# Linear recurrence: root in its own buffer, a head's closing after the next head's third selection, level factors on VectorE

**Profiler page.** How to read it: one execution, slowest core, us unless ns; L and a number is a source line. 1 busy time by engine, 2 the same in 40 slices (tenths; PEclk the granted TensorE clock), 3 DMA queues, 4 the chain that set the end, 5 groups by cost and what they waited for, 6 DMA issues and landing times. The chain is left out here.

```text
span 2404.7 us, 47436 instructions
## 1 busy us (share of the span) xinstructions
PE 2279.9 (95%) x17886; PEld 1889.8 (79%) x17886; DVE 1245.0 (52%) x1971; ACT 1099.6 (46%) x1874; POOL 726.5 (30%) x810
## 2 busy tenths in 40 slices
PE   7999999999989999999987989999999999999999
PEld 7956666666688999999976979989997676666658
DVE  4134556566443667766666155675212355655552
ACT  4155544554344444545553146664212654445541
POOL 1234322333030223322224314552321532322311
PEclk9999999999999999999987999999999999999999
DMA  4020433434332111111102211111113033434333
GB/s 162 18 76 4 127 111 107 116 100 117 114 113 72 46 55 39 54 55 47 54 21 78 74 45 40 42 46 53 62 36 134 13 92 111 119 97 116 110 106 141
DMA packets 104282, 187.69 MB, mean 78 GB/s; under 512 B 15722, under 2 KB 84332, under 8 KB 102916
## 3 DMA queue, kind: packets, MB, share of 16 engines
q1 hardware_dynamic: 104068, 184.81, 24.6%
HBM read 164.84 MB, written 19.92 MB: 77 GB/s over the span
## 5 line engine op out<-in xcount | busy, mean ns | idle before, releaser
L1617 POOL TENSOR_TENSOR latents_t_lo<-pages_t,latents_t_hi 128x256 fp32r<-128x256 f32 x256 | 187.7, 733 | 551.7 <-ACT latents_t_hi L1858 551.0
L2020 DVE TENSOR_REDUCE sums<-w_uq 128x8 f32<-128x512 f32 x256 | 175.2, 684 | 264.5 <-ACT w_uq L1866 264.2
L1866 ACT ACTIVATE w_uq<-ps 128x512 f32<-128x512 f32 x256 | 152.8, 597 | 211.3 <-PE ps L1702 210.5
L2323 PE MATMUL ps<-src_hi,w_hi 128*128 128x344 f32 x720 | 240.4, 334 | 3.0 <-ACT normed L2479 2.6
L1702 PE MATMUL ps<-w_uk_hi,latents_t_hi 128*128 128x512 f32 x512 | 236.6, 462 | 1.2 <-POOL latents_t_lo L1617 1.2
L2323 PE MATMUL ps<-src_hi,w_lo 128*128 128x344 f32 x720 | 231.6, 322 | 0.0
L2323 PE MATMUL ps<-src_lo,w_hi 128*128 128x344 f32 x720 | 231.4, 321 | 0.0
L1702 PE MATMUL ps<-w_uk_lo,latents_t_hi 128*128 128x512 f32 x512 | 204.0, 398 | 0.0
L1702 PE MATMUL ps<-w_uk_hi,latents_t_lo 128*128 128x512 f32 x512 | 203.6, 398 | 0.0
L1875 ACT ACTIVATE latents<-ps,bias,rq 128x256 f32<-128x256 f32 (+7 forms) x128 | 106.1, 829 | 131.2 <-DVE bias L2034 117.5
L831 PE MATMUL ps<-carried_src,w_hi 128*128 128x344 f32 x816 | 153.4, 324 | 11.5 <-DVE carried_src L887 9.2
(11 more groups left out here) (375 smaller groups left out, 5382.5 us busy)
## 6 DMA issues: line engine op xcount, KB each, us to landing
pages_t<-in_pages_t SPq DMA_DIRECT2D x256, 208.0 KB, 2.6
pages<-in_pages SPq DMA_DIRECT2D x256, 128.0 KB, 2.1
w_slots<-in_w_hgrn SPq DMA_DIRECT2D x30, 512.0 KB, 3.6
w_slots<-in_w_mla_in SPq DMA_DIRECT2D x17, 512.0 KB, 3.6
x_home<-residual SPq DMA_DIRECT2D x2, 4128.0 KB, 14.8
w_slots<-in_w_rg SPq DMA_DIRECT2D x14, 512.0 KB, 3.4
residual<-in_x SPq DMA_DIRECT2D x8, 516.0 KB, 8.6
residual<-in_x SPq DMA_DIRECT2D x1, 4128.0 KB, 13.6
```

What stands on the lines that cost most here:

```text
L1617: nc.gpsimd.tensor_tensor(lat_lo[:, g % DEPTH, :, :].rearrange("p k t -> p (k t)"), ring[:, g % RING, 0:KVL], lat_hi[:, g % DEPTH, :, :].r ...
L1866: nc.scalar.activation(sq[:, g % 2, :], keys(g), ACT.Square).then_inc(squared, 1)
L2020: nc.vector.tensor_reduce(ss[:, b % 2, p, :], sq[:, g % 2, :].rearrange("p (h d) -> p h d", h=H), AX.X, ALU.add).then_inc(ssum, 1)
L2323: mm = nc.tensor.matmul(bank[:, 0:TT], w[:, slot, kk, :], x[:, kk, cols], start=(kk == 0 and m == 0), stop=(kk == KD - 1 and m == 2))
```

**Old kernel.**

- Median of 3 runs: 2405.84 us (2404.24 to 2407.06)
- Profiled execution: 2406.53 us, span 2404.7 us
- Busy in the span: PE 2279.9 us (95%), DVE 1245.0 (52%), ACT 1099.6 (46%), POOL 726.5 (30%)
- 910 to 978 us, one head in the middle (68.00 us): PE 64.79, DVE 45.65, ACT 34.67, POOL 18.69; granted clock 1.00
- 1250 to 1290 us, most of the last head (40.00 us): PE 23.67, DVE 39.23, ACT 20.60, POOL 27.01; granted clock 0.56
- Idle of PE before the level products (L2378), all 8 heads: issue 29.2 us, DVE factor (L2707) 24.6, DVE selection (L2717) 17.1, POOL factor (L2625) 8.6

**Computes.**

```python
def gla_chunk(state, inp):
    q, k, v, g = inp
    bcum = jnp.cumsum(g, axis=2)
    inter = jnp.einsum('bhtk,bhkv->bhtv', q * jnp.exp(bcum), state)
    diff = jnp.where(causal, bcum[:, :, :, None, :] - bcum[:, :, None, :, :], -jnp.inf)
    att = jnp.einsum('bhtk,bhtsk,bhsk->bhts', q, jnp.exp(diff), k)
    o = inter + jnp.einsum('bhts,bhsv->bhtv', att, v)
    blast = bcum[:, :, -1:, :]
    new_state = jnp.exp(blast[:, :, 0, :])[..., None] * state \
        + jnp.einsum('bhsk,bhsv->bhkv', k * jnp.exp(blast - bcum), v)
    return new_state, o

def hgrn_out(o, gate, g_norm, w_out):
    ...
    o = rmsnorm(o.transpose(0, 2, 1, 3), g_norm).reshape(b, s, B_WIDTH).astype(gate.dtype)
    return (o * jax.nn.silu(gate)) @ w_out
```

**Patch.** The squares and roots get a buffer `root` of their own. `finish` of the head before moves from behind the first selection of a head to behind the selection at level 2 (and ahead of the weight split there). The seven lower factors and the factor for the state move from GpSimd to VectorE: each lower factor directly behind the upper one, the state's factor ahead of the last selection. GpSimd keeps the scaling of the sample state, the sample's sum `ns` (it now comes as soon as the outer products are there), and three splits of the output projection's input in the last head.

```diff
-        sqo = z[:, 1, :]
-        rs = z[:, 1, :]
+        rs = sqo = st.sb("root", [P, T])[:, :]
...
-                for l in range(LEVELS):
-                    half = P >> (l + 1)
-                    pool.wait_ge(exped, 17 * h + (2 * l + 2))
-                    if l == 1:
-                        wait(pool, og_done, h)
-                    if l >= 2:
-                        pool.wait_ge(att_summed, 8 * h + l)
-                    nc.gpsimd.tensor_tensor(halves(z[:, l % 2, 0:SEQ], half)[:, :, 0, :],
-                                            halves(dd[:, l % 2, 0:SEQ], half)[:, :, 0, :],
-                                            halves(k[:, 0:SEQ], half)[:, :, 0, :], ALU.mult).then_inc(zp_done, 1)
-                    if is_last(h) and l in (3, 4):
-                        out_lo(l - 3)
-                    if l == 2:
-
-                        pool.wait_ge(outer, 2 * h + 2)
-                        pool.wait_ge(sin_scaled, h + 1)
-                        nc.gpsimd.tensor_tensor(ns[:, :, :], ns[:, :, :], sin[:, :, :], ALU.add) \
-                          .then_inc(ns_done, 1)
-                pool.wait_ge(exped, 17 * h + 15)
-                pool.wait_ge(att_summed, 8 * h + 7)
-                nc.gpsimd.tensor_tensor(z[:, 1, 0:SEQ], dd[:, 1, 0:SEQ], k[:, 0:SEQ], ALU.mult) \
-                  .then_inc(zp_done, 1)
+                if is_last(h):
+                    out_lo(0)
+                    out_lo(1)
+                pool.wait_ge(outer, 2 * h + 2)
+                pool.wait_ge(sin_scaled, h + 1)
+                nc.gpsimd.tensor_tensor(ns[:, :, :], ns[:, :, :], sin[:, :, :], ALU.add) \
+                  .then_inc(ns_done, 1)
...
+                    dve.wait_ge(exped, 17 * h + (2 * l + 2))
+                    dve.wait_ge(k_done, h + 1)
+                    nc.vector.tensor_tensor(halves(z[:, l % 2, 0:SEQ], half)[:, :, 0, :],
+                                            halves(dd[:, l % 2, 0:SEQ], half)[:, :, 0, :],
+                                            halves(k[:, 0:SEQ], half)[:, :, 0, :], ALU.mult).then_inc(zp_done, 1)
...
-                    finish(h - 1, 1 - u)
...
+                    if l == 2 and (not isinstance(h, int) or h > 0):
+                        finish(h - 1, 1 - u)
                     if following is not None and l in (2, 5):
                         weight_lo(following, 2 if l == 2 else 3)
+                dve.wait_ge(exped, 17 * h + 15)
+                dve.wait_ge(att_summed, 8 * h + 7)
+                nc.vector.tensor_tensor(z[:, 1, 0:SEQ], dd[:, 1, 0:SEQ], k[:, 0:SEQ], ALU.mult) \
+                  .then_inc(zp_done, 1)
                 pick(LEVELS)
```

**Forecast.** The prediction took TensorE to bound the middle heads and VectorE the last; six middle heads losing 6 to 13 us and the last 0 to 3 us led to 2415 us, range 2400 to 2424.

**Outcome.** Run time went up by 0.95%.

| | before | after |
|---|---|---|
| Median | 2406.45 us (4 runs, 2404.24 to 2410.53) | 2428.27 us (4 runs, 2425.92 to 2433.79) |
| Ratio | | 1.0095, 95% interval 1.0074 to 1.0115 |
| Span of the profiled execution | 2404.7 us | 2424.1 us |

The account below looks back on a forecast made before the run.

Parts of the forecast that it names:

- That TensorE bounds the middle heads, and only its idle time can be won or lost: Middle heads: TensorE busy 64.79 of 68.00 us, with named idle time of about 2.9 us a head.
- Level 2 about 1 us later, level 3 about 2.2 us later: Middle heads: VectorE's longer chain makes these levels ready later by about 1 and 2.2 us.
- The parts that the prediction names for level 3: VectorE's chain: four factors add 2.7 us, the sum's cost offsets the weight split's; a factor-beside-difference cost and 0.93 us go.
- So six middle heads lose about 1 to 2.2 us each, 6 to 13 us: Six middle heads: the later levels 2 and 3 lengthen each by about 1 to 2.2 us, 6 to 13 us.
- A last head 0 to 3 us longer: Last head, VectorE-bound: moved factors add about 6 us, most GpSimd contention goes; a loss of 0 to 3 us.
- The strongest way to the other side: Level 3 keeps its time: 1.5 us won in six heads, last head some 4 shorter, about 2393; faster by over 0.2%: 0.17.

**Why the prediction was right in its direction and too low in its size.**

**Main cause.** In heads 1 to 6 TensorE waited longer for VectorE at the products of levels 2 and 3: its waits for the level products grew from 15.4 to 27.2 us, and the low clock cost 13.8 us there against 3.4. Six of the seven falls of the clock stand within or behind a wait of 2.4 to 2.7 us. With the sum alone started after level 3 the ratio to the kernel before fell from 1.0095 to 1.0001; with the closing alone behind the selection of level 4, to 1.0008; with the closing put back to its old place, to 1.0033; with sum and closing both later, to 0.9945. The losses by sum and closing don't add up simply: either one taken off the chain gives nearly all of it back.

VectorE's chain from the silu of q to the last factor of level 3 became 2.3 us longer (head 1). Four lower factors came onto it, 2.4 us. GpSimd's sample sum, now started early, stalled the two differences of levels 2 and 3 by 2.2 us (4.56 us instead of 2.35), where before it had stalled a weight split by 1.2. The closing of the head before, 2.5 us of work, was on this chain in both kernels; but ahead of level 1 it had filled time in which VectorE now waits for TensorE (0.75 us), and now all of it stands between level 2 and level 3. Against that, VectorE no longer waits 0.94 us for ScalarE, and a difference that ran beside a GpSimd factor takes 1.2 us and not 2.3.

**That TensorE bounds the middle heads, and only its idle time can be won or lost: half right.** Apart from waits and clock, six heads take 388 to 391 us in all eight kernels. The time lost at the low clock is the second quantity, and the prediction had no term for it.

**Level 2 about 1 us later, level 3 about 2.2 us later: right in number, in part by luck.** Counted from the silu of the head's q, in head 1 the level-2 product started at 17.31 us before and 18.48 after (+1.17), and the level-3 product at 23.47 and 25.83 (+2.36). The two products before, in TensorE's timeline (silu at 837.85 us):

```profile
855.16 0.75 PE L2378 MATMUL ps<-normed 128*32 128x32 f32 x64 [0.61 <-POOL normed L2625]
861.32 0.76 PE L2378 MATMUL ps<-normed 128*32 128x32 f32 x64 [1.43 <-DVE normed L2707]
```

The parts that the prediction names for level 3 don't add up to its 2.2 us. It had 2.7 us for four factors, let the sum's cost cancel against the weight split's, and took off 0.93 us for ScalarE and the cost of a factor beside a difference, 1.1 us by the rows of this head: about 0.7 us. In the run the sum cost 1.0 us more than the weight split gave back (2.2 against 1.2), and VectorE's wait of 0.75 us for TensorE came on top.

**"So six middle heads lose about 1 to 2.2 us each, 6 to 13 us": the step that failed.** They lost 20.7 us. Heads 1 and 2 lost 2.4 us each, which is the shift of level 3; heads 3, 5 and 6 lost 5.8, 3.9 and 3.8; head 4 lost 2.5, from a start that already held 3.4 us lost to the low clock. The waits grew by 11.8 us, inside the forecast; the missing term is the clock, +10.4 us. In the kernel before, the granted clock was full in five of these six heads, waits of up to 1.5 us notwithstanding; after, every one of them has 3.4 us or more at 1.2 GHz, 1.7 us lost for each 3.4. The forecast also took half a chain's shift as its lower end, without a row that spoke for it.

**A last head 0 to 3 us longer: right up to the end of its levels, but not at the end of the program.** From the silu of its q to the first product of `att` with the values it took 47.83 us before and 48.91 after, 1.1 us more. By the end of the products that follow, with the values and the states in turn, it was 0.5 us ahead (53.04 and 52.50): there the kernel before ran 3.4 us at the low clock, from 48.5 us on, and the kernel after at the full one. To the end of the program it was 0.8 us less.

**The strongest way to the other side, VectorE freed from GpSimd's contention and the old waits won (about 2393 us): not in this order of the work, but nearly so in another.** With sum and closing both behind level 3, and all factors on VectorE, the kernel took 2396.8 us, and no wait above 0.52 us was left at the level products of these heads. So the moved factors by themselves are not the loss, though they are 2.4 us of the chain to level 3. With the closing moved to between levels 2 and 3 and the factors left on GpSimd, the kernel took 2432.2 us, as slow as the whole change: there the closing was stalled by GpSimd (3.48 and 1.98 us instead of 1.28 and 1.23). With the closing behind the selection of level 4 and the factors on GpSimd it took 2408.1 us, no faster than before.

**What to carry to other kernels.**

Work that nobody waits for soon (a closing, a sum for later) belongs behind the last place where the bounding engine still waits for this engine's chain; ahead of it, each microsecond that doesn't fill time in which this engine would have waited anyway can go straight into the span. When an operation is released earlier, look at what it will now run beside: the sum was 2.39 us of work and cost VectorE 2.2 us. And where TensorE bounds, a longer wait should be priced with the clock that may follow it; here that nearly doubled the loss.

**What the runs showed of the hardware.**

A GpSimd operation and a VectorE operation that both read two tensors in SBUF did not share, they took turns: the two differences beside the sum took 4.56 instead of 2.35 us, and the sum 3.31 instead of 2.39, as if the sum had waited for the first difference and the second for the sum. The closing's first operation grew from 1.28 to 3.48 us beside such a sum. The Trainium skill, in "SBUF — State Buffer", section "SBUF: two separate sides", says that the two engines' shared pair of ports is an exclusive lock held for a whole instruction, with the other one fully blocked; these numbers agree with it. The masked selection, which takes its values from PSUM, kept its length beside GpSimd: in the heads of the kernel before, 1.28 to 1.38 us where GpSimd was at work for over half of it and 1.29 to 1.32 where it was not, for instance 1.30 us at 921.81 us next to a GpSimd factor.

In heads 1 to 6 of the changed kernel the clock fell to 1.2 GHz seven times: six times within a wait of 2.4 to 2.7 us or in the projection piece behind it, once (head 3) 12 us after the silu with no wait of a level product ahead. It came back after some 3.4 us, once (head 3, at level 3) after about twice that. But not every such wait was followed by a fall: in heads 4 to 6 of the changed kernel the first wait (2.6 to 2.7 us) was not, and the second was. Nor did every fall follow a wait: taking the changed kernel with its variants of sum, closing or both later, 12 of 23 falls in these heads come 11.9 to 12.7 us after the silu with no such wait ahead. With the closing at level 4 and the factors on GpSimd, on the other hand, waits of 1.43 to 1.47 us in each of these heads brought no fall among the levels. With sum and closing both later, head 3 shows a fall about 12 us after its silu, where TensorE was busy without a gap, with small products in part:

```profile
978.00:980.00 2.00, 2.00 (x23) 1.93 (x22) 1.29 (x1) 0.00 (x0) 0.00 (x0) 1.00 0.72 254
980.00:982.00 2.00, 2.00 (x39) 1.82 (x39) 1.26 (x3) 0.00 (x0) 0.00 (x0) 0.61 0.00 0
982.00:984.00 2.00, 2.00 (x9) 2.00 (x8) 2.00 (x3) 0.80 (x2) 0.00 (x0) 0.54 0.00 0
```

What decides in which heads that happens was not tried, and is open; that the longer waits brought the falls behind them fits the changed kernel, but is not shown by it.
